# Squares of eight wide norms added on VectorE before the ones-matmul

**Profile.** The page is one execution under the profiler, slowest core; times in us unless marked ns, Lnnn a source line. Parts: engine busy times, 40 slices in busy tenths (PEclk is TensorE's granted clock), DMA queues, the critical chain, the costliest instruction groups (busy, mean ns, idle before and its releaser), DMA issues.

```text
span 1213.6 us, 17823 instructions; the slowest of 8 cores (1212.1 to 1213.6 us)
## 1 busy us (share of the span) xinstructions
PE 1185.8 (98%) x6457; PEld 587.7 (48%) x6457; DVE 535.4 (44%) x915; ACT 428.7 (35%) x567; POOL 189.2 (16%) x216
## 2 busy tenths in 40 slices
PE   6899999999999999999999999999999999999997
PEld 3466666655444444444444444444444444444444
DVE  4422332244337763275743377542667422332235
ACT  3321011123455532457233565324573133102113
POOL 0010000000001431124300024311143000000000
PEclk9999999999999999999999999999999999999999
DMA  8589544443555447745464554478445254855645
GB/s 172 107 140 184 94 67 66 73 69 51 83 78 84 67 65 118 118 64 79 73 97 72 86 75 68 75 107 121 70 63 86 43 84 76 132 82 87 115 79 140
DMA packets 36644, 109.46 MB, mean 90 GB/s; under 512 B 4048, under 2 KB 10704, under 8 KB 36560
## 3 DMA queue, kind: packets, MB, share of 16 engines
q0 software_dynamic: 23504, 90.55, 50.1%
q1 hardware_dynamic: 12912, 17.74, 5.5%
q10 hardware_dynamic: 144, 0.03, 0.0%
HBM read 190.45 MB, written 8.39 MB: 164 GB/s over the span
## 4 chain that ended last, share of the span: by engine, by line
PE 90%; DVE 4%; ACT 2%; issue 2%; DMA 1%; POOL 0%; DVEq 0%; SPq 0%; ACTq 0%; POOLq 0%
PE psf L612 25%; PE psf L616 24%; PE psf L636 23%; PE psm L819 4%; PE psm L730 2%; PE psm L753 2%; PE psm L664 2%; PE psm L742 2%; DVE pc_sb L1091 2%; DMA wf_sb<-wup 1%; DVE hm_sb L984 1%; PE ps_s L767 1%; PE psm L782 1%; PE psm L794 1%; PE psm L715 1%
## 5 line engine op out<-in xcount | busy, mean ns | idle before, releaser
L612 PE MATMUL psf<-h_sb,wf_sb 128*128 128x512 bf16 (+1 forms) x1464 | 324.3, 364 | 1.6 <-DMA wf_sb<-wup 1.6
L616 PE MATMUL psf<-h_sb,wf_sb 128*128 128x512 bf16 (+1 forms) x1464 | 324.1, 364 | 0.0
L636 PE MATMUL psf<-a_sb,wf_sb 128*128 128x512 bf16 (+2 forms) x1606 | 313.5, 353 | 0.1
L1005 DVE TENSOR_TENSOR a_sb<-silu_sb,psf 128x512 bf16<-128x512 bf16 (+1 forms) x198 | 127.1, 643 | 418.9 <-PE psf L616 316.9
L888 ACT ACTIVATE silu_sb<-psf 128x512 bf16<-128x512 f32 (+1 forms) x198 | 110.9, 561 | 339.5 <-PE psf L612 330.6
L636 PEld LDWEIGHTS psf<-a_sb,wf_sb 128*128 128x128 bf16 x1606 | 153.5, 98 | 147.9 <-issue 1.4
L616 PEld LDWEIGHTS psf<-h_sb,wf_sb 128*128 128x128 bf16 x1464 | 143.3, 98 | 150.9
L612 PEld LDWEIGHTS psf<-h_sb,wf_sb 128*128 128x128 bf16 x1464 | 140.3, 98 | 145.7 <-issue 5.1
L1014 DVE SCALAR_TENSOR_TENSOR x_sb<-psf,x_sb 128x512 f32<-128x512 f32 (+2 forms) x152 | 91.2, 605 | 157.3 <-PE psf L636 157.0
L507 POOL DMA_DIRECT2D wf_sb<-wup x84 | 45.4, 541 | 516.6 <-PE psf L616 315.7
L863 ACT ACTIVATE sq_sb<-x_sb 128x2048 bf16<-128x2048 f32 x26 | 49.5, 1905 | 143.1 <-PE psm L664 104.0
(11 more groups left out here) (100 smaller groups left out, 820.0 us busy)
## 6 DMA issues: line engine op xcount, KB each, us to landing
wf_sb<-wup POOLq DMA_DIRECT2D x84, 512.0 KB, 6.0
wf_sb<-wdn POOLq DMA_DIRECT2D x31, 704.0 KB, 7.8
wm_sb<-win POOLq DMA_DIRECT2D x24, 512.0 KB, 7.1
wm_sb<-wout POOLq DMA_DIRECT2D x16, 512.0 KB, 6.6
outT<-x_sb SPq DMA_DIRECT2D x24, 256.0 KB, 3.7
x_sb<-xT SPq DMA_DIRECT2D x2, 2048.0 KB, 19.4
x_sb<-xT SPq DMA_DIRECT2D x8, 384.0 KB, 7.5
wm_sb<-wup POOLq DMA_DIRECT2D x4, 512.0 KB, 9.2
```

What stands on the lines that cost most here:

```text
L612: m = pe.h.matmul(pg[:, 0:n], w[:, 0, d, :], h_sb[:, d, c0:c0 + n], start=d == 0, stop=d == 7)
L616: m = pe.h.matmul(pu[:, 0:n], w[:, 1, d, :], h_sb[:, d, c0:c0 + n], start=d == 0, stop=d == 7)
L636: m = pe.h.matmul(po[:, 0:n], w[:, l, k * 128:(k + 1) * 128], a_sb[:, l, c0:c0 + n], start=l == 0, stop=l == 10)
L1005: dve.h.tensor_tensor(a_sb[:, lf % 11, c0:c0 + n], silu_sb[:, g % 2, 0:n], BANK["up", g][:, 0:n], ALU.mult).then_inc(d_a, 1)
```

**Starting point.**

- measured, median of 3: 1217.1 us (lowest 1215.65)
- the profiled execution's own time: 1215.12 us
- its span, slowest core: 1213.6 us (cores 1212.1 to 1213.6)
- TensorE (PE) busy: 1185.8 us, 98%
- VectorE (DVE) busy: 535.4 us, 44%
- ScalarE (ACT) busy: 428.7 us, 35%
- GpSimd (POOL) busy: 189.2 us, 16%
- granted TensorE clock: 0.993 to 0.996

**Computes.**

```python
def rmsnorm(x, g):
    xf = x.astype(jnp.float32)
    y = xf * lax.rsqrt(jnp.mean(xf * xf, axis=-1, keepdims=True) + EPS) * g.astype(jnp.float32)
    return y.astype(x.dtype)
...
        x = x + FFN_RES * swiglu(rmsnorm(x, ffn1_norm_g[l]), ffn1_w_gate[l], ffn1_w_up[l], ffn1_w_down[l])
        h = rmsnorm(x, mix_norm_g[l])
        proj = h @ w_in[l] + b_in[l]
...
        x = x + (y @ w_out[l] + b_out[l])
        x = x + FFN_RES * swiglu(rmsnorm(x, ffn2_norm_g[l]), ffn2_w_gate[l], ffn2_w_up[l], ffn2_w_down[l])
    return rmsnorm(x, final_norm_g)
```

**Modification.** For eight wide norms (`ADDED`) VectorE adds four rows of squares to one, in two instructions per part, and two matmuls sum both parts. The added row goes to rows 6 and 7 of hm_sb, the mixer's normed x. ScalarE's next squares wait for the adds instead of the matmuls. The steps of these norms lie in every other slot: squares, nothing, adds and squares, nothing, adds, nothing, sum. The mixer's norm of tile t1 begins at slot 23 instead of 30.

```diff
+def added_steps(slots, key, at, lags):
+
+    for lag, steps in zip(lags, ([("sq", key, 0)], [("ad", key, 0), ("sq", key, 1)], [("ad", key, 1)],
+                                 [("st", key, 0), ("rs", key)], [("ap", key, 0)], [("ap", key, 1)]), strict=True):
         slots[at + lag] += steps
...
-    norm_steps(slots, ("nm", t1), 30)
+    added_steps(slots, ("nm", t1), 23, (0, 2, 4, 6, 8, 10))
...
-    norm_steps(slots, ("n2", t0), 60, (0, 2, 4, 5, 6))
+    added_steps(slots, ("n2", t0), 60, (0, 2, 4, 6, 7, 8))
...
+def ADDED(key):
+
+    return key in (("n1", 2), ("n1", 3), ("nm", 1), ("nm", 3), ("n2", 0), ("n2", 2), ("nf", 0), ("nf", 1))
...
 def whole_norm(key):
     n = len(NORM_PARTS(key))
+    if ADDED(key):
+        return ([[("sq", key, 0)], [], [("ad", key, 0), ("sq", key, 1)], [], [("ad", key, 1)], [],
+                 [("st", key, 0), ("rs", key)]] + [[("ap", key, i, 4)] for i in range(4)])
...
+    sa_sb = hm_sb[:, 6:8, :]
...
+            elif ADDED(key):
+                for half in range(2):
+                    pe.wait_ge(d_ad, NO["ad", key, half])
+                    m = pe.h.matmul(pq, ones_sb[:, :], sa_sb[:, half, :], start=half == 0, stop=half == 1)
+                last = True
...
-            act.wait_ge(p_st, SQ_AFTER[key, part])
+            for done in SQ_AFTER[key, part]:
+                act.wait_ge(p_st if done[0] == "st" else d_ad, NO[done])
...
+        def ad(step):
+            _, key, part = step
+            i = NO[step]
+            dve.wait_ge(*SQ_DONE[key, part])
+            dve.h.tensor_tensor(sq_sb[:, 0:2, :], sq_sb[:, 0:2, :], sq_sb[:, 2:4, :], ALU.add).then_inc(d_ah, 1)
+            if i > 2:
+                dve.wait_ge(p_st, NO["st", ADDS[i - 3], 0])
+            dve.wait_ge(d_ah, i)
+            dve.h.tensor_tensor(sa_sb[:, part, :], sq_sb[:, 0, :], sq_sb[:, 1, :], ALU.add).then_inc(d_ad, 1)
```

More of the change, by code:

```diff
@@ L72, in norm_steps @@
         slots[at + lag] += steps
+def added_steps(slots, key, at, lags):
+    for lag, steps in zip(lags, ([("sq", key, 0)], [("ad", key, 0), ("sq", key, 1)], [("ad", key, 1)],
+                                 [("st", key, 0), ("rs", key)], [("ap", key, 0)], [("ap", key, 1)]), strict=True):
+        slots[at + lag] += steps
 def mixer_slots(p, t0, t1):
@@ L299, in build_program @@
     d_yg, d_wo, d_far, d_sq, d_sk = [semaphore(n) for n in ("d_yg", "d_wo", "d_far", "d_sq", "d_sk")]
+    d_ah, d_ad = [semaphore(n) for n in ("d_ah", "d_ad")]
     g_pn, g_yg, g_ap = [semaphore(n) for n in ("g_pn", "g_yg", "g_ap")]
@@ L320, in build_program @@
     SQ_SLOT, SQ_AFTER = {}, {}
-    ring, taken = 0, [0, 0, 0, 0]
+    ring, taken = 0, [None, None, None, None]
     for step in ORDER:
@@ L329, in build_program @@
             SQ_SLOT[key, part] = slots[0]
-            SQ_AFTER[key, part] = max(taken[s] for s in slots)
+            SQ_AFTER[key, part] = sorted({taken[s] for s in slots if taken[s]}, key=str)
             for s in slots:
-                taken[s] = NO["st", key, part] if key[0] != "y" else NO["st", key, 0]
+                if key[0] == "y":
+                    taken[s] = ("st", key, 0)
+                else:
+                    taken[s] = ("ad" if ADDED(key) else "st", key, part)
             ring = (slots[-1] + 1) % 4
@@ L351, in build_program @@
                 rows_d += len(rows)
+    ADDS = [step[1] for step in ORDER if step[0] == "ad"]
     RS_KEYS = [step[1] for step in ORDER if step[0] == "rs"]
@@ L873, in rs @@
                 n, scale = TILE[key[1]][1], 1.0 / 1024
-                act.wait_ge(p_st, NO["st", key, len(NORM_PARTS(key)) - 1])
+                act.wait_ge(p_st, NO["st", key, 0 if ADDED(key) else len(NORM_PARTS(key)) - 1])
             if i >= 2:
@@ L992, in sq @@
             dve.wait_ge(x_in[f"{key[1]}_{part // 2}"], 32 if key[1] == "a2" else 16)
-            dve.wait_ge(p_st, SQ_AFTER[key, part])
+            for done in SQ_AFTER[key, part]:
+                dve.wait_ge(p_st, NO[done])
             for c0, c1, src in x_pieces(key[1]):
@@ L1114, in wo @@
                                        ALU.add, ALU.add).then_inc(d_wo, 1)
-        do = {"sq": sq, "ap": ap, "up": up, "dn": dn, "bp": bp, "v": v, "z": z, "ln": ln, "C": shifted, "N": summed,
+        do = {"sq": sq, "ad": ad, "ap": ap, "up": up, "dn": dn, "bp": bp, "v": v, "z": z, "ln": ln, "C": shifted, "N": summed,
               "M": masked, "gm": gm, "wo": wo}
```

**Effect.** Change in run time: +0.21%.

The changed kernel takes 1218.59 us (median of 21 runs), the kernel before 1215.84 us beside it; the ratio is 1.0021, 95% interval 1.0014 to 1.0028. It is 2.75 us slower, and I had forecast 9 us faster. In 5 of the 21 runs after and 4 before, a die had a lower clock and the time was over 1262 us; the ratio leaves these slow runs out, and the medians of the others are 1218.27 and 1215.73 us.

The account below looks back on a forecast made before the run. TensorE, busy for 1185.8 of 1213.6 us, was taken to bound the kernel wherever the change acts. From 1217.1 us, 10.7 for removed matmuls came off and 2 for adds not hidden was added: 1208.4 us, range 1204 to 1214.

Parts of the forecast that it names:

- the 29 forecast: On VectorE: 16 pairs of bf16 adds at about 1.8 us a pair, 29 us in all, mostly hidden.
- A matmul that goes away is worth its issue time: On TensorE in the eight norms: 48 of 104 ones-matmuls go, taking off 10.7 to 12.3 us, unless VectorE turns up late.
- the 0.54 us: Beside attention: TensorE's wait for a pair of mask multiplies that took 5.63 us while GpSimd ran its own products.
- I take off 2 us for all of it: Allowance of 2 us for adds not hidden: evictions and masks pushed back in the mixers, late rows at the first pass's end.
- pushing work back by a few tenths each: In the two mixers' second norms: adds delay evictions and masks by a few tenths of a us each.
- two empty slots for cover: Two slots between squares and adds, and between adds and sum, each some 2.5 us, mostly hide the adds.
- The crowding at the end of the first pass: Second FFN half, first pass: 22 slots instead of 14 in the same 24 groups; last normed rows about 1 us late.
- The strongest way to the other side: Each first add meets GpSimd's products, takes 2.8 us and over; all 16 cost 0.8 us: 1219 us; no separate chance given.

**Why the prediction was wrong.**

**The main cause.** The change gained its matmuls beside the FFN products and lost more than that in the two mixers. The two FFN passes that hold the mixers took 338.4 and 336.6 us before and 341.5 and 340.0 after, 6.5 us more together, while the rest of the kernel gained 4.6 us and lost 1.0. Runs that did one part at a time split the 6.5 us, by the sum of both passes. Cutting 24 ones-matmuls in the old slots, with nothing in their place, gave 675.0 to 671.8, a gain of 3.2 us. The new slots, with two matmuls and adds of 8 columns (0.3 us a pair), gave 676.3, a loss of 4.5. The full width of the adds gave 681.5, a loss of 5.2. In the other order, with eight matmuls kept in the new slots, the slots cost 3.9 us (678.9) and the matmuls gave back 2.6. Either way the adds' time on VectorE is the largest term, and the places of the steps the next.

**How 1.1 us of adds costs 2.6 us a mixer.** The adds were not long: 0.68 and 0.42 us, 20.7 us in all against the 29 forecast. But the first pair of the mixer norm waits in VectorE's queue behind the multiplies that mask attention's weights (the masks, 4.62 us for a pair that takes 1.3 alone), and its second add took 1.93 us in both mixers, since GpSimd's 2.14 us product had begun before it. This pair so took 2.7 us, of which 1.5 are that one meeting. If the delay is passed on in full, about 1.5 of the 2.6 us are its, an estimate from these rows; no run took the meeting away and left the adds. ScalarE's next squares wait for these adds, and behind them stand the copy of the attention output and later that of the transposes, whose PSUM banks TensorE needs: it waited 1.84 us at the transposes and 0.45 us at the sum. With adds of 8 columns both waits were gone and each of the two passes 2.6 us shorter. Moving the squares behind the first copy only traded these two waits for waits of 1.35 us at attention's own sum of squares and 0.63 us at the norm's, and on the core with an undisturbed clock saved nothing: 341.5 and 340.0 us, as before the move. The whole kernel took 1221.19 us, since on seven cores the clock fell after these waits. The wait that the trace names was only where TensorE first met the chain.

**On the second add's 1.93 us.** The Trainium skill, SBUF — State Buffer, section "SBUF: two separate sides", says that a VectorE instruction with two SBUF inputs and a GpSimd instruction that reads SBUF take one port pair as an exclusive lock, and that the later one blocks fully. The trace agrees: GpSimd's product ran from 416.20 to 418.34 us, the add from 416.70 to 418.63, and 418.34 plus the usual 0.42 is 418.76, 0.13 us past the add's measured end. The product, begun during the first add, took 2.14 us where it takes 1.89 elsewhere.

**"A matmul that goes away is worth its issue time" (10.7 us taken).** True beside the FFN products: the stretch before the first mixer and the last gate and up products gained 2.0 and 2.6 us of 2.6 each. False in the mixers: of 5.2 us, 3.2 came. TensorE is busy over 99% of those two passes before, but only just ahead of the masks (5.6 us a pair with GpSimd's products beside them). Before the product of the masked weights and v (PV) its wait grew from 0.54 to 1.17 us and a second one of 0.20 appeared. I had the 0.54 us in front of me and read it as a small loss, when it said that the slack there was used up.

**"I take off 2 us for all of it" is the step that failed.** It stood for all that the adds would cost, and the forecast was 1217.1 - 10.7 + 2 = 1208.4 us. I named the places rightly, the second norms of the mixers beside GpSimd's products, and priced them as pushing work back by a few tenths each. In the mixers alone the terms were 5.2 us for the adds, 4.5 for the slots and 2.0 of matmul time that came back as waiting, 11.7 us in all; with the 1.0 us at the end and 0.6 of the first stretch that is some 13 us in the place of the 2. The slot term was missing altogether: I had taken two empty slots for cover and not asked what moved. Two things did. The sum of the mixer norm moved ahead of the masks, so it covers none of their time; with two matmuls and narrow adds that is small, a wait before PV of 1.38 us against 1.17 in the old slots. And the products of the second norm (n2 of the first tile) moved two slots nearer to the output projection, which is the larger part, as the waits show: TensorE reached it 1.3 us sooner than before (598.15 against 599.42 us), VectorE came to its first eviction there 0.7 us later (602.69 against 602.00), and TensorE waited 1.8 us in each mixer, where it had waited for at most 0.3.

```profile
599.42 7.07 PE L819 MATMUL psm<-qu_sb,wm_sb 128*128 128x512 bf16 x32
...
602.00 0.74 DVE L1113 SCALAR_TENSOR_TENSOR x_sb<-psm,cvec_sb,x_sb 128x512 f32<-128x512 f32 x1
```

```profile
598.15 3.62 PE L845 MATMUL psm<-qu_sb,wm_sb 128*128 128x512 bf16 x16
...
602.69 1.39 DVE L1151 SCALAR_TENSOR_TENSOR x_sb<-psm,cvec_sb,x_sb 128x512 f32<-128x512 f32 x2
...
603.57 3.61 PE L845 MATMUL psm<-qu_sb,wm_sb 128*128 128x512 bf16 x16 [1.80 <-DVE x_sb L1151]
```

The first two lines are of the kernel before, the others of the changed one. Putting these products one of the two slots back brought 0.4 us a mixer, because the same rows then ran into both of GpSimd's products (6.48 us for four rows, 2.72 alone). Both slots back, with the adds in place, was not tried.

**The crowding at the end of the first pass (about 1 us forecast).** It did not show: the slowest core enters pass 1 2.4 us ahead, of the 2.6 us that twelve matmuls are worth. The crowding that did cost was at the other end. On that core the output stores of tiles 0 and 1 come in a shorter time, eight from 1133.7 to 1162.0 us instead of from 1118.4 to 1160.5, their median landing is 7.3 us instead of 4.1, and the last down weights land in 10.7 us instead of 8.8: TensorE waits 1.1 us for them. That the stores do it is argued from these rows and was not tried, and they can't be all of it: with two matmuls in the mixer norms' old slots and no adds, the stores stood as in the kernel before, and three of the eight cores still waited 1.0 to 1.9 us for these weights. With the adds in the FFN norms alone this wait was 1.3 to 2.9 us, by core, and the kernel took 1213.84 us, 2.1 us less than before instead of the 4.2 expected.

**The rival.** The strongest way to the other side was put at 1219 us, half a microsecond from the result, for the reason that every first add meets GpSimd's products and each of 16 pairs costs 0.8 us. That the number fits is luck. Such a meeting held up two of the 16 pairs, and in them the second add; all first adds took 0.67 to 0.69 us, and the norms outside the mixers lost nothing of the kind. In the two mixers the order of the queues passed the delay on to TensorE.

**What to carry to other kernels.**

Before taking work off a nearly full engine, look at that stretch for waits of even half a microsecond: there another chain already sets the pace, and the work removed was filling its time. Work moved to an idle engine is priced by what stands behind it in the in-order queues that wait for it and by what it meets there, not by its duration alone, so give it to stretches without such chains: beside the FFN products 4.6 of 5.2 us were gained, though with the adds there alone the whole kernel won only 2.1 us, since the end grew. And when a fix only moves a named wait to the next step, the chain in front of both is the cause.

**What was not expected of the hardware.**

- TensorE's clock fell in the middle of a busy kernel after short waits. With waits that ended 1.5 us apart, of 1.35 and 0.63 us, seven of eight cores show a granted clock of 0.83 over the 10 us around them, that is, part of it at the lower of the two levels, and lost 1.5 us in each pass; the eighth had the same waits and kept 1.00. With 1.84 and 0.45 us, ended 4 us apart, in the changed kernel none fell. One wait of 2.5 to 2.9 us for weights went with a fall on three cores of three; single waits of 1.3 to 2.3 us, in this run and in those with the n2 norm earlier and with the narrow adds, did not. A wait can so cost more than its length: core 0's was 1.4 us longer than core 1's, and its last stretch 3.6 us longer.
- VectorE's products of two SBUF inputs took up to 4.6 times as long with GpSimd's beside them: 0.42 to 1.93 us for one add, 1.3 to 5.6 for a mask pair, 2.72 to 6.48 for four normed rows.
- A ones-matmul of 512 columns costs 0.216 us from start to start. The busy time of its group, 0.257 us each, counts the tail of the last one of each run too.
